# Neighbouring rows of a weight on one partition, and one 2 MB transfer for each gate and each up matrix

## The diff under test

A partition p holds, of gate and up, rows 8p to 8p + 7 instead of rows p, 128 + p, ...; of down rows 4p to 4p + 3. So 16 KB (gate, up) or 8 KB (half of down) of a partition lie together in memory, where it was 2 KB and 4 KB. The two halves of a gate or up matrix become one transfer, which waits for the last split of the slot's former matrix. The order of the contraction changes with the rows, so the columns of the tokens (`dealt`) and of the gate and up results (`act_gate_or_up_out`) are reordered as they are copied; the views read with a stride and write without one.

```diff
-                for half in range(2):
-                    if e >= 2:
-                        sp.wait_ge(*low(ph, e - 2, part, 2 * half + 1))
-                    elif half == 0 and p.prev_gu[q] is not None:
-                        wait(sp, *p.prev_gu[q])
-                    k = slice(4 * half, 4 * half + 4)
-                    sp.dma_start(B.gu[q][:, k, :], w[ph.layer, e][:, k, :]).then_inc(s.gu_in[q], 16)
+                if e >= 2:
+                    sp.wait_ge(*low(ph, e - 2, part, 3))
+                elif p.prev_gu[q] is not None:
+                    wait(sp, *p.prev_gu[q])
+                sp.sem_inc(s.gu_in[q], 16)
+                sp.dma_start(B.gu[q][:], w[ph.layer, e]).then_inc(s.gu_in[q], 16)
...
-                sp.dma_start(B.dn[q][:], ph.wd[ph.layer, e][:, 2 * half:2 * half + 2, :]).then_inc(s.dn_in[q], 16)
+                sp.dma_start(B.dn[q][:], ph.wd_rows[ph.layer, e][:, 2 * half:2 * half + 2, :]).then_inc(s.dn_in[q], 16)
...
-        nc.scalar.copy(B.gut[:, part, :], PS[:, part, :]).then_inc(s.gut_out, 1)
+        nc.scalar.copy(B.gut[:, part, :].rearrange("p (c f) -> p c f", c=4),
+                       PS[:, part, :].rearrange("p (f c) -> p c f", c=4)).then_inc(s.gut_out, 1)
...
+    def dealt(ph, x, t, source=False):
+
+        if not isinstance(ph, Packed):
+            return x[:, t, :]
+        return x[:, t, :].rearrange("p (c k) -> p k c" if source else "p (k c) -> p k c", k=KD)
...
-            nc.scalar.copy(B.xhi[:, t, :], B.x[:, t, :]).then_inc(sem("x_hi"), 1)
+            nc.scalar.copy(dealt(ph, B.xhi, t), dealt(ph, B.x, t, True)).then_inc(sem("x_hi"), 1)
...
-            nc.vector.tensor_tensor(B.xlo[:, t, :], B.x[:, t, :], B.xhi[:, t, :].bitcast(F32),
-                                    SUB).then_inc(sem("x_lo"), 1)
+            nc.vector.tensor_tensor(dealt(ph, B.xlo, t), dealt(ph, B.x, t, True),
+                                    dealt(ph, B.xhi, t).bitcast(F32), SUB).then_inc(sem("x_lo"), 1)
...
-            ph = Packed(f"E{i}", routed(a["w_gate"]), routed(a["w_up"]), routed(a["w_down"]), i)
+            rows = lambda w_: w_.rearrange("l e (p k) f -> l e p k f", p=P)
+            ph = Packed(f"E{i}", rows(a["w_gate"]), rows(a["w_up"]), routed(a["w_down"]), rows(a["w_down"]), i)
```

More of the change, by code:

```diff
@@ L119, with __init__ @@
     caps, maxx, experts, units, lg_bank = (HALF, HALF + P), 7, 16, 2, 4
-    def __init__(self, tag, wg, wu, wd, layer):
+    def __init__(self, tag, wg, wu, wd, wd_rows, layer):
         self.tag, self.wg, self.wu, self.wd, self.layer = tag, wg, wu, wd, layer
+        self.wd_rows = wd_rows
 def program(nc, a, out, phases):
```

## The computation

```python
scores = jax.nn.sigmoid(jnp.dot(xt, router_w))           # 256 x 16
...                                                      # best group of 4, top 2 in it -> combine (256 x 16)
for e in range(N_EXPERTS):                               # 16
    h = jax.nn.silu(xt @ w_gate[e]) * (xt @ w_up[e])     # w_gate, w_up: 1024 x 512 float32, 2 MB each
    out = out + combine[:, e:e + 1] * (h @ w_down[e])    # w_down: 512 x 1024 float32, 2 MB
```

## The kernel as it stood

| what | value |
|---|---|
| time, median of 3 runs | 2533.16 us |
| profiled execution, its own time | 2532.43 us |
| its span in the trace | 2530.6 us |
| PE busy | 2328.5 us (92%) |
| DVE busy | 1749.7 us (69%) |
| ACT busy | 1396.9 us (55%) |
| mean granted TensorE clock | 0.938 |
| moved by DMA | 621.79 MB, 246 GB/s |
| packets over 2 KB up to 8 KB / over 512 B up to 2 KB | 114436 / 279776 (of 406187) |

### One profiled run, no edit

How to read it: one execution, slowest core, us unless ns; L and a number is a source line. 1 busy time by engine, 2 the same in 40 slices (tenths; PEclk the granted TensorE clock), 3 DMA queues, 4 the chain that set the end, 5 groups by cost and what they waited for, 6 DMA issues and landing times.

```text
span 2530.6 us, 30617 instructions
## 1 busy us (share of the span) xinstructions
PE 2328.5 (92%) x11058; PEld 1827.1 (72%) x11058; DVE 1749.7 (69%) x2151; ACT 1396.9 (55%) x1847; POOL 26.3 (1%) x39
## 2 busy tenths in 40 slices
PE   7889999798999988897999798999999999999897
PEld 5777887686788866755887466888887887788543
DVE  2578999445899974525544466998997998899302
ACT  2448888233688853313443354777776777677200
POOL 0000000000000000010000000000000000000000
PEclk9979999898899998858999898999999999999799
DMA  7369998353899963205561107999998999999584
GB/s 258 106 223 358 354 359 313 110 184 116 311 347 355 354 213 112 67 29 183 188 214 50 55 1 255 366 326 326 367 366 301 366 353 309 346 359 311 186 268 165
DMA packets 406187, 621.79 MB, mean 246 GB/s; under 512 B 11828, under 2 KB 291604, under 8 KB 406040
## 3 DMA queue, kind: packets, MB, share of 16 engines
q1 hardware_dynamic: 399328, 606.56, 69.6%
q0 software_dynamic: 3408, 11.46, 1.3%
q10 hardware_dynamic: 3304, 1.78, 0.3%
HBM read 618.71 MB, written 1.06 MB: 245 GB/s over the span
## 4 chain that ended last, share of the span: by engine, by line
PE 68%; DVE 17%; DMA 5%; issue 5%; ACT 4%; SPq 0%; DVEq 0%; ACTq 0%
PE ps L455 21%; PE ps L485 10%; DVE block_lo L1076 8%; PE ps L1671 6%; PE ps L827 4%; DMA gu_raw<-moe_w_up 4%; PE ps L1666 3%; PE ps L1450 2%; PE ps L900 2%; PE ps L842 2%; ACT block_hi L965 2%; PE ps L858 1%; DVE y_lo L1102 1%; PE ps L1678 1%; PE ps L497 1%
## 5 line engine op out<-in xcount | busy, mean ns | idle before, releaser
L665 DVE TENSOR_TENSOR gu_lo<-gu_raw,gu_hi 128x1024 fp32r<-128x1024 f32 x396 | 467.2, 1221 | 79.0 <-ACT gu_hi L574 76.0
L574 ACT CAST gu_hi<-gu_raw 128x1024 fp32r<-128x1024 f32 x396 | 395.2, 1049 | 31.0 <-PE ps L455 16.5
L1076 DVE TENSOR_TENSOR block_lo<-gu_raw,block_hi 128x1024 fp32r<-128x1024 f32 x256 | 298.4, 1217 | 9.8 <-ACT block_hi L965 8.1
L455 PE MATMUL ps<-gu_hi,xe_hi 128*128 128x512 f32 x704 | 285.2, 405 | 10.6 <-DVE gu_lo L665 7.2
L455 PE MATMUL ps<-gu_hi,xe_lo 128*128 128x512 f32 x704 | 277.2, 394 | 0.0
L455 PE MATMUL ps<-gu_lo,xe_hi 128*128 128x512 f32 x704 | 276.4, 393 | 0.0
L965 ACT CAST block_hi<-gu_raw 128x1024 fp32r<-128x1024 f32 x256 | 252.5, 1050 | 10.8 <-PE ps L827 9.5
L679 DVE TENSOR_TENSOR dn_lo<-dn_raw,dn_hi 128x1024 fp32r<-128x1024 f32 x198 | 234.6, 1218 | 18.1 <-ACT dn_hi L581 18.0
L581 ACT CAST dn_hi<-dn_raw 128x1024 fp32r<-128x1024 f32 x198 | 200.2, 1048 | 24.3 <-PE ps L485 23.8
L827 PE MATMUL ps<-block_hi,pair_x 128*128 128x512 f32 x512 | 206.0, 402 | 0.0
L827 PE MATMUL ps<-block_lo,pair_x 128*128 128x512 f32 x512 | 202.4, 395 | 0.0
(11 more groups left out here) (417 smaller groups left out, 4219.3 us busy)
## 6 DMA issues: line engine op xcount, KB each, us to landing
gu_raw<-moe_w_gate SPq DMA_DIRECT2D x99, 1024.0 KB, 7.6
gu_raw<-moe_w_up SPq DMA_DIRECT2D x99, 1024.0 KB, 10.2
dn_raw<-moe_w_down SPq DMA_DIRECT2D x99, 1024.0 KB, 11.8
gu_raw<-w_gate SPq DMA_DIRECT2D x64, 1024.0 KB, 7.6
gu_raw<-w_up SPq DMA_DIRECT2D x64, 1024.0 KB, 7.6
dn_raw<-w_down SPq DMA_DIRECT2D x64, 1024.0 KB, 7.4
gu_raw<-even_w_in SPq DMA_DIRECT2D x12, 1024.0 KB, 10.9
gu_raw<-ffn_w_gate SPq DMA_DIRECT2D x11, 1024.0 KB, 5.4
```

The source lines that it names most:

```text
L455: mm = pe.matmul(gu_bank(t), left(ph, k, t, pa, b), (B.guhi, B.gulo)[pw][:, k, :], start=(k == 0 and n == 0), stop=(k == KD - 1 and n == 2 ...
L574: nc.scalar.copy(B.guhi[:, 2 * kg:2 * kg + 2, :], B.gu[q][:, 2 * kg:2 * kg + 2, :]).then_inc(s.gu_hi, 1)
L665: nc.vector.tensor_tensor(B.gulo[:, r, :], B.gu[q][:, r, :], B.guhi[:, r, :].bitcast(F32), SUB).then_inc(s.gu_lo, 1)
L1076: nc.vector.tensor_tensor(B.wlo[:, b, :], raw_block(ph, e, part, kg)[0], B.whi[:, b, :].bitcast(F32), SUB).then_inc(s.dn_lo if part == 2 e ...
```

## On the chip

About level: a run takes 0.24% more time than it did.

| | before | after |
|---|---|---|
| time, median | 2533.26 us (2527.03 to 2540.99, 20 runs) | 2538.80 us (2533.69 to 2543.24, 20 runs) |
| ratio after / before, 95% interval | | 1.0024 [1.0016, 1.0033] |
| profiled execution, its own time | 2532.43 us | 2542.56 us |
| its span in the trace | 2530.6 us | 2540.7 us |
| PE / DVE / ACT busy | 2328.5 / 1749.7 / 1396.9 us | 2328.1 / 1753.6 / 1400.6 us |

The kernel is slower by 5.5 us, 0.24%; the interval is 4 to 8 us. The two profiled executions lie 10.1 us apart, so their difference overstates that of the medians; the traces serve to find where a step got longer, not for the total.

What follows compares the result with a forecast made beforehand. The prediction took TensorE to bound the mixtures' steady part, with DMA just as full but no wait ending on it. Transfers counted 0, and strided copies 0 if their reads cost nothing, giving 2534 us, range 2526 to 2547.

Steps and rivals of the forecast that it cites:

- TensorE is the pace of the steady part, so the transfers do not count: First block's mixtures, steady part: TensorE busy 19.5 to 20.0 of 20 us; sooner transfers shorten nothing on the chain.
- A later, larger transfer still comes in time, with some 15 us to spare: Gate and up loads: 2 MB lands in about 11 us, issued about 3 us later, slot reused after 35 us; term 0.
- The copies of the gate and up results have room in ScalarE's time: Steady part of the mixtures: ACT has 3 us free in 20, so two copies 0.6 us longer each fit.
- If the strided reads cost nothing the sum is 0; if they double it is 7 us in all, with a third of a chance: Reordered x_hi, x_lo and gate/up copies on the mixtures' chain: free reads add 0, doubled instructions 7 us, a third likely.
- the case that was given only a third: Strided reads double the reordered copies: about 2.6 us each mixture, 1 us more for x_hi, 7 us in all.

## Review

### Why the prediction was right, and where its sum was short

The forecast was 2534 us, in a range of 2526 to 2547, with "within 0.3%" the likeliest. The kernel took 2538.8 us against 2533.3 us before, 0.24% slower, ratio 1.0024 [1.0016, 1.0033]. So it lies within the range and within 0.3%, but the interval reaches past 0.3%, and the forecast itself, in effect no change, is 5 us short.

The main cause: in front of each of the two mixtures of the first block, the copies that make x_hi (the rounded high part) and x_lo (the rest) of the tokens now read SBUF 8 floats (32 bytes) apart. That took the ScalarE copy from 1.05 to 2.1 us and the VectorE subtraction from 1.22 to 2.0 us, and both engines do this ahead of xT, the transposed tokens, for which TensorE waits at the router. The kernel before with nothing but such strided copies took 2538.2 us, ratio 1.0029 [1.0017, 1.0041]. The kernel after with xT made first, and the copies still slow, took 2531.9 us, and the kernel before with xT first 2531.1 us, both against 2532.1 us for the kernel before timed beside them.

Point by point:

- *TensorE is the pace of the steady part, so the transfers do not count.* Right on the transfers. A step (one expert) takes 17.5 us before and after, at the full clock, and the DMA share fell from 0.99 to about 0.90 with no gain. Putting the two 1 MB halves back into the kernel after gave 2537.3 us, ratio 1.0025 [1.0014, 1.0036]; putting the single 2 MB transfer into the kernel before gave 2529.4 us, ratio 0.9990 [0.9977, 1.0003]. Neither moves the time by what the change did. That the chain stays on TensorE, which the prediction said of the steady part, holds for the one step that it read (216.57 to 234.10 us), but not for the stretch: followed back from 440 to 180 us, the chain of the kernel before runs for 38% through VectorE's splits of the weights and for some 32% through TensorE's products. Over the windows from 260 to 380 us TensorE is busy 19.8 us of 20 and VectorE 18.7 us. So two engines stand near the pace, and from 180 to 440 us no wait of either ended with a DMA, before or after.
- *A later, larger transfer still comes in time, with some 15 us to spare.* Right. The landing time was put at about 11 us and is 8.7 us (a half took 7.6 us). A gate transfer issued at 348.7 us lands, by that median, at about 357.4 us, and its slot's next split starts on ScalarE at about 377.8 us: an estimate of 20 us to spare.
- *The copies of the gate and up results have room in ScalarE's time.* It was not needed: with a step of 4 floats in PSUM they take 0.59 us, as without. Only the x copies became slower.
- *If the strided reads cost nothing the sum is 0; if they double it is 7 us in all, with a third of a chance.* This is the step that failed. The forecast took the cost of the strided reads as 0, and the case that was given only a third is nearer to what came: x_hi took 2.0 times as long and x_lo 1.6 times. For that case 3.6 us were reckoned for each mixture; measured up to the start of xT, x_hi brought 1.0 us, x_lo 1.6 us and the gate and up copy nothing, 2.6 to 2.7 us together. That is 5.3 us for both mixtures, near the 5.5 us between the medians; the 7 us of that case were 1.5 us too many. So a forecast of no change came out within 0.3% by luck: the term that it left out is 0.24% of the time, with an interval up to 0.33%.
- *Nothing was said of the clock.* TensorE's idle time ahead of the router rose from between 1.3 and 1.6 us to between 3.7 and 5.0 us in the traces with strided copies ahead of xT. In all six such stretches (two mixtures each of the kernel after, the same with 1 MB halves, and the kernel before with strided x copies) the 32 router products then ran at a granted clock of 0.50, 1.2 GHz, and took 7.0 us. In the ten other stretches they took 7.0 us twice, both in a first mixture, and 4.3 to 5.0 us eight times, at 0.72 to 0.85. So in the traces an xT that came 2.6 us later put the first gate product 3.0 us later in the first mixture and 4.0 to 5.4 us in the second. No run changed the clock alone; that it follows from the longer idle time is read from these sixteen stretches.

The distances from the residual addition ahead of a mixture to its first gate product add up to 74.5 us for the two mixtures of the kernel before and to 81.4 to 82.8 us in the three kernels with slow copies, 7 to 8 us more, where the medians differ by 5.2 to 6.1 us. Of that, 5.3 to 5.4 us come from the later xT, and the 1.6 to 3.1 us behind it go with the lower clock. So 1 to 3 us of these distances do not show in the medians; whether they are given back later or are chance in single traces was not settled. Likewise making xT first shortened these distances of the kernel before by 2.5 us, and its time by 1.0 us with an interval that includes zero.

The Trainium skill, in its page "SBUF — State Buffer", section "Door 1: The DMA port swizzle", says that "SBUF has **16-byte cachelines**" and that an access which crosses to a new line pays a penalty, so that float32 can be strided up to 4 elements for free. By that rule a read 8 floats apart takes a new line for each element, and the traces agree: 1.05 to 2.1 us on ScalarE, 1.22 to 2.0 us on VectorE, and 192 to 337 ns for a weight load of TensorE that reads its columns that far apart. Writes that far apart, beside such reads, added nothing (2.11 against 2.13 us); no run has them alone.

### What to carry to other kernels

A new order of weights in memory has to be matched by a reordering of the activations. Price each strided view by its step: here a read of SBUF 8 floats apart made an instruction 1.6 to 2.0 times as long, and a read of PSUM 4 floats apart cost nothing. Then look for which of these views stands between two dependent steps of the engine that sets the pace. When one does, move it behind the copy that others wait for: here that gave back the whole loss, with the copies as slow as before the move. The transfers, with which no wait ended, gave nothing, though the DMA share fell from 0.99 to about 0.90.

### What the runs showed of the hardware

- Strided writes beside strided reads cost nothing more: with both 8 floats apart, x_hi took 2.11 us, with the read alone 2.13 us. A second strided operand cost nothing more either: x_lo took 1.97 us in the median with both operands read 8 floats apart, 1.98 us with one.
- ScalarE was not slower when it read PSUM with a step of 4 floats: 586 ns median for 128 x 512, before and after.
- A stationary operand of TensorE read 8 floats apart loads in 337 ns instead of 192 ns, also at a granted clock of 1.00. With 512 gather products that read so the kernel took 2599.0 us, 67 us more than the 2532.1 us of the kernel before beside it.
- At about the same bytes the mean DMA share of the windows from 260 to 380 us was 0.91 with 2 MB transfers in 16 KB pieces, 0.97 with 2 MB transfers in 2 KB pieces, 0.96 with 1 MB transfers in 8 KB pieces, and 1.00 with 1 MB transfers in 2 KB pieces, as before. In the kernels with 16 KB and 8 KB pieces the down matrices came in 8 KB pieces too, otherwise in 4 KB.
